# Hybrid decoder step: token rows of keys and values turned ahead of the fifth output products, key tiles 0 to 24 copied by ScalarE alone

### Which function is being tuned?

```python
def project(x, norm_g, w_in):
    z = jnp.dot(rmsnorm(x, norm_g), w_in)          # q | k | v | u, 512 columns each
...
    # samples: 1024 cached keys and values for each of 8 sequences
    q, k, v, u = project(hs, norm_mix_g[l], w_in[l])
    k_all = jnp.concatenate([cache_k[l].astype(k.dtype), k], axis=1)
    v_all = jnp.concatenate([cache_v[l].astype(v.dtype), v], axis=1)
    attn = dilated_attention_sample(q, k_all, v_all, n_buf)
    ssm_y, h_last = s5_ssm(u, h0, *ssm_p)          # h_t = a h_(t-1) + b u_t, y = Re(c h) + d u
    hs = finish_layer(hs, attn, ssm_y, *tail)      # gelu, half-GLU, output projection, experts
    k_out, v_out = k, v                            # the new key and value rows are outputs too
```

### What was edited?

The six `kv_tokens` go ahead of `c_h(4)` and `bu(6)`; `c_h(5)` and `c_h(6)` go behind later groups of key tiles. `keys(21, 25)` goes ahead of the state products of the samples, which wait for `hs`. ScalarE copies all of tiles 0 to 24; VectorE no longer copies 21 and 23, and takes its share from tile 25 on as before. `decays(7)` moves behind the copy of tile 9.

```diff
+SHARED_FROM = 24
...
@@ ScalarE
-            decays(7)
...
-            for n in range(20):
+            for n in range(25):
                 key_tile(n)
-            key_tile(20)
+                if n == 9:
+                    decays(7)
             prompt_exp(0)
-            key_tile(22)
             prompt_exp(1)
-            key_tile(24)
             prompt_out(0)
             prompt_out(1)
@@ VectorE
             prompt_maxima(0)
             prompt_maxima(1)
-            key_tile(21)
             prompt_normalise(0)
-            key_tile(23)
             prompt_normalise(1)
@@ TensorE
             def keys_evicted(upto):
-                by_act = min(upto, 20) + max(upto - 20 + 1, 0) // 2 if upto > 20 else upto
-                if upto <= 20 or upto % 2:
-                    pe.wait_ge(S["ktA"], by_act)
+                if upto <= SHARED_FROM or upto % 2:
+                    pe.wait_ge(S["ktA"], upto - max(upto - SHARED_FROM, 0) // 2)
                 else:
-                    pe.wait_ge(S["ktD"], (upto - 20) // 2)
+                    pe.wait_ge(S["ktD"], (upto - SHARED_FROM) // 2)
...
+            for n in range(6):
+                kv_tokens(n)
             c_h(4)
             bu(6)
-            for n in range(6):
-                kv_tokens(n)
             keys(0, 6)
             scores(0)
-            c_h(5)
             bu(7)
             keys(6, 11)
             scores(1)
+            c_h(5)
             keys(11, 16)
             scores(2)
-            c_h(6)
             keys(16, 21)
             scores(3)
+            c_h(6)
...
             prompt_scores(0)
             prompt_scores(1)
+            keys(21, 25)
             pe.wait_ge(S["hs"], 1)
             pe.wait_ge(S["yS_ready"], 3)
             (state products of the samples)
             ins.then_inc(S["ysps"], 1)
-            keys(21, 25)
             c_h(NPAIR - 1)
```

### Where does the old version spend its time?

The page is one execution under the profiler, slowest core; times in us unless marked ns, Lnnn a source line. Parts: engine busy times, 40 slices in busy tenths (PEclk is TensorE's granted clock), DMA queues, the critical chain, the costliest instruction groups (busy, mean ns, idle before and its releaser), DMA issues.

```text
span 1203.4 us, 29949 instructions
## 1 busy us (share of the span) xinstructions
PE 1080.9 (90%) x10891; PEld 499.4 (41%) x10891; DVE 412.9 (34%) x1244; ACT 217.5 (18%) x396; POOL 82.2 (7%) x117
## 2 busy tenths in 40 slices
PE   8997899999988899899989886999989868999885
PEld 7775554444332344334433332344434323444332
DVE  5999765532222222222222211222222212222221
ACT  3213552211111111111111100111111101111111
POOL 2179400000000000000000000000000000000000
PEclk9998999999999999989998978899999989999998
DMA  8724886948999999999999999999999999999995
GB/s 235 280 88 143 291 271 261 355 202 330 418 422 419 421 420 420 419 421 417 420 420 420 421 419 421 420 401 419 420 420 411 420 419 422 411 420 420 421 420 232
DMA packets 80884, 446.18 MB, mean 371 GB/s; under 512 B 16800, under 2 KB 18144, under 8 KB 31776
## 3 DMA queue, kind: packets, MB, share of 16 engines
q1 hardware_dynamic: 80800, 445.00, 91.6%
HBM read 442.46 MB, written 2.51 MB: 370 GB/s over the span
## 4 chain that ended last, share of the span: by engine, by line
PE 42%; SPq 24%; DMA 20%; DVE 7%; issue 4%; ACT 2%; POOL 0%; DVEq 0%; POOLq 0%; ACTq 0%
SPq L515 22%; PE ps L1757 15%; DMA ring<-in_w_moe_dram 8%; PE ps L1765 7%; DMA tmp<-in_w_moe_dram 7%; PE ps L1706 3%; PE ps L1750 2%; PE ps L1628 2%; DMA x<-in_w_moe_dram 2%; DMA uni<-in_w_moe_dram 2%; PE ps L1734 2%; PE ps L1745 1%; PE ps L1438 1%; SPq L340 1%; PE ps L1732 1%
## 5 line engine op out<-in xcount | busy, mean ns | idle before, releaser
L1757 PE MATMUL ps<-ring,uni 128*32 128x512 f32 x1800 | 218.9, 613 | 42.3 <-DMA ring<-in_w_moe_dram 29.4
L1757 PEld LDWEIGHTS ps<-ring,uni 128*32 128x32 f32 x1800 | 58.3, 110 | 193.8 <-issue 121.2
L1765 PE MATMUL ps<-ring,uni 128*32 128x256 f32 x1856 | 110.7, 381 | 13.9 <-DMA ring<-in_w_moe_dram 13.9
L1257 DVE TENSOR_SCALAR uni<-ps 128x256 f32<-128x256 f32 x51 | 21.6, 424 | 289.9 <-PE ps L1757 289.9
L1278 DVE COPY uni<-ps 128x256 f32<-128x256 f32 x50 | 21.2, 424 | 216.5 <-PE ps L1745 216.5
L817 ACT ACTIVATE uni<-uni 128x256 f32<-128x256 f32 x51 | 21.2, 416 | 400.0 <-DVE uni L1257 400.0
L817 ACT ACT_TABLE_LOAD x51 | 65.4, 1283 | 88.4 <-issue 88.4
L1706 PE MATMUL ps<-uni 128*32 128x256 f32 x1248 | 80.7, 393 | 0.6 <-DVE uni L1199 0.6
L1765 PEld LDWEIGHTS ps<-ring,uni 128*32 128x32 f32 x1856 | 55.8, 110 | 57.4 <-DMA ring<-in_w_moe_dram 19.9
L1356 PE MATMUL ps<-accT,ring 128*128 128x288 f32 x256 | 64.3, 409 | 0.6 <-issue 0.6
L1734 PE MATMUL ps<-uni 32*128 32x256 f32 x832 | 63.6, 422 | 0.0
(11 more groups left out here) (389 smaller groups left out, 1280.4 us busy)
## 6 DMA issues: line engine op xcount, KB each, us to landing
ring<-in_w_moe_dram SPq DMA_DIRECT2D x212, 1024.0 KB, 25.0
tmp<-in_w_moe_dram SPq DMA_DIRECT2D x35, 1024.0 KB, 26.6
x<-in_w_moe_dram SPq DMA_DIRECT2D x34, 1024.0 KB, 26.2
kv_rows<-in_w_moe_dram SPq DMA_DIRECT2D x18, 1024.0 KB, 26.8
w_glu<-in_w_moe_dram SPq DMA_DIRECT2D x17, 1024.0 KB, 26.5
mixer<-in_w_moe_dram SPq DMA_DIRECT2D x17, 1024.0 KB, 26.6
uni<-in_w_moe_dram SPq DMA_DIRECT2D x17, 1024.0 KB, 25.9
accT<-in_w_moe_dram SPq DMA_DIRECT2D x17, 1024.0 KB, 26.2
```

The lines of the kernel that those rows point to most:

```text
L1257: ts(glu_b, ps[:, 5, 0:NQ], LIMIT, None, ALU.min).then_inc(S["glin"], 1)
L1757: ins = mm(hidden(q), xe[:, k % 2, quarter(k // 2)], slot(turn, k)[:, :, NQ * q:NQ * q + NQ], start=False, stop=(k == 7), skip_group_check ...
L1765: ins = mm(ps[quarter(q), 7, 0:NQ], mt[:, m, quarter(k - 8)], slot(turn, k)[:, m, NQ * q:NQ * q + NQ], start=(k == 8 and m == 0), stop=(k ...
```

### How long did it take before?

| | |
|---|---|
| median of 3 runs | 1205.9 us (1205.47 to 1206.25) |
| span of the profiled execution | 1203.4 us |
| TensorE (PE) busy | 1080.9 us, 90% |
| VectorE (DVE) busy | 412.9 us, 34% |
| ScalarE (ACT) busy | 217.5 us, 18% |
| GpSimd (POOL) busy | 82.2 us, 7% |
| chain that ended last | PE 42%, SPq 24%, DMA 20%, DVE 7% |
| DMA queue q1 | 445.00 MB, 91.6% of 16 engines |

### What was expected?

GpSimd's last state half was taken to bound the stage, whose earlier end passes to the kernel's end: 1205.9 - 2.4 = 1203.5, raised to 1204.2 us for an even chance of a 1 to 3 us clock loss; range 1201.8 to 1207.3.

### What happened to the run time?

The edit hardly moved the run time (+0.26%).

The changed kernel takes 1209.5 us (median of 20 runs, 1208.2 to 1213.1) against 1206.8 us for the kernel before (20 runs, 1204.7 to 1211.1). The ratio is 1.0026, 95% interval 1.0019 to 1.0034: slower by 2.3 to 4.1 us. The profiled execution spans 1208.5 us, against 1203.4.

The account below looks back on a forecast made before the run.

Parts of the forecast that it names:

- what bounds the end of the stage: At the last output products: they need GpSimd's last state half, ready at 133.2, which neither TensorE's order nor the copies hurry.
- the size of the gain: Last output products can start at 133.2 instead of 135.58: 2.4 us gained, not 8.
- what reaches the experts passes to the end one for one: Behind the stage, expert-weight refills wait for TensorE, so an earlier end of the stage should pass wholly to the kernel's end.
- the new wait and its danger: Ahead of the last output products TensorE idles about 3.1 us, and its clock may fall as in the first hole.
- the price of the clock: Just ahead of the prompt attention: half clock over some 3 us of matmuls costs 1 to 3 us, even chance.
- the sign: Whole kernel: faster by over 0.2% has chance 0.36, within 0.2% 0.53, slower 0.11.
- the strongest way to the other side: Behind the new wait: clock falls as long as before, ten microseconds of matmuls double, about 5 us more, ending at 1208.5.
- the normalised probabilities hang on the last output products: Behind the last output products: normalised probabilities and sample maxima depend on these products and move with them.

### Why was the prediction wrong?

**Right: what bounds the end of the stage, and the size of the gain.** The prediction was that the token rows fill TensorE's wait of 4.4 us, that TensorE then comes about 6.5 us earlier to the key tiles, and that only 2.4 us of this get past GpSimd's last state half. In the profile after, the key tiles start at 101.98 instead of 108.03, though the profile was slow in its first 20 us; the token rows took 3.8 us there and not the 5.08 that the prediction put in, a length read at half clock. And the last output products start 0.14 us behind that half instead of 2.39 us: 2.25 us. With four unread products in TensorE's two new waits the gain shows in the time too: the changed kernel then takes 1203.3 us against 1207.2 for the kernel before (ratio 0.9968, 0.9955 to 0.9981), and its last output products start 2.23 us earlier.

**Right: that what reaches the experts passes to the end one for one.** In the profiles the stretch from the first refill of expert weights to the end takes 927.6 us before and 927.8 after, and 927.6 to 928.3 in the five variants that were run, however much earlier or later that refill came. Ahead of that refill there is an exception, told under "Open".

**Right in kind: the new wait and its danger.** The prediction named about 3.1 us of idleness ahead of the last output products; the profile shows 3.2 us there, and 2.0 us more ahead of the sample state products, which the prediction didn't count. It said that the clock may fall there.

**Wrong: the price of the clock, and with it the sign.** The step that failed was "half clock over some 3 us of matmuls, 1 to 3 us, an even chance". This is the main cause of the measured outcome: behind the new waits the clock fell, and it stayed low through the attention that follows. In the profile of the changed kernel the granted clock stood at 0.50 in every window from 134 to 148, about 17 us in all, and the stretch from the last output products to the first sample values took 21.4 us instead of 15.8, 5.6 us more. Less the 2.25 us gained that is 3.4 us slower; the runs have 2.7 us (interval 2.3 to 4.1). It is shown by filling the waits, with the work of the other engines left as it was: with four unread products in them the same kernel has a clock of 1.00, the stretch takes 15.8 us, and the time goes from 1209.5 to 1203.3 us. The Trainium skill ("TensorE: Matmul & The Clock Gate", section "Terms") puts the penalty at the slow time multiplied by the share of clock that is missing; by that page it would be 17 x 0.5 = 8.5 us, an estimate. This trace has less, 5.6 us. Two parts of the difference show: of the 17 us, 2.7 lie in the wait for GpSimd, where no product is slowed, and the 0.57 us that TensorE waited for VectorE ahead of the turning of the sample probabilities in the kernel before are gone at half clock.

The kernel before held the number that was wanted. Its wait of 4.4 us was followed by a clock of 0.50 until past 106, some ten microseconds, though TensorE had work from 98.3 on. The prediction quoted the fall, took its length only for the strongest way to the other side (half clock for ten microseconds, 5 us, 1208.5 us), and gave a slower kernel 11%. That way was the true one, though the fall lasted 17 us and not ten. An even chance was also too mild: the clock fell in the profiled execution of the change and in those of the two variants that kept a wait of 2.1 us or more here (token rows put back, key tiles 21 to 24 put back), and the shortest of the twenty runs of the changed kernel took 1208.2 us.

**Not in the prediction: the price depends on the place.** The kernel before paid for the fall ahead of its fifth output products only in part. With that wait filled by four unread products it takes 1204.2 us (ratio 0.9978), and its last output products start 1.8 us earlier; behind them the attention has no such slack, and there a fall costs 5.6 us. The change moved the fall from the cheap place to the dear one: its profile shows 1.00 from 90 to 132, where the kernel before had its fall, and 0.50 behind that.

**Not the cause.** Key tiles 21 to 24 ahead of the state products: with them put back the kernel takes 1210.7 us. The early token rows alone: with them put back it takes 1209.4 us, because the exponentials then start at 135.9, behind ScalarE's four copies and its table load of 1.28 us, and TensorE waits 2.1 us for the probabilities and loses its clock there. The order of ScalarE's program thus costs in that variant, but not in the change, where the probabilities are ready 1.8 us before they are wanted. The variant with the token rows put back also shows that the prediction was wrong to say that the normalised probabilities hang on the last output products: these started at 134.5, and the probabilities were ready only at 137.6.

**Open.** Between the first sample values and the first refill the stretch varies from 122.7 to 125.4 us over the seven profiles. Before and after it is the same (124.5). It goes with another fall of the clock: the kernel before, the change, and the change with ten unread products stand at half clock for about 3.4 us between 236 and 246 and take 124.5 to 125.4 us; the other four keep 1.00 there and take 122.7 to 123.3 us, among them the change with four unread products (123.3). So about 1 us of the 3.8 us between the medians 1203.3 and 1207.2 may come from elsewhere than the last output products; whether that is chance was not tried. Nor is it shown why the fall lasted 17 us here and ten in the kernel before.

### What carries over to other kernels?

When a change lets TensorE arrive earlier than the engine it waits for, ask what runs right behind the new wait: if that has no slack, count the clock loss over at least the length that the trace shows behind a wait that is there already (ten microseconds here, where 17 came), and not only over the next few matmuls. A wait that can't be removed can be filled with unread products into a free PSUM bank, sized by the duration that a trace shows for one (0.91 us for a 128x512 f32 product here): ten of them cost what they saved (ratio 1.0028), four turned 0.26% slower into 0.32% faster. Two profiles can differ in the clock of code that they share, so compare stretches between two events before comparing spans.

### What did the runs show of the hardware that was not expected?

- The low clock outlasted its cause by far: in the changed kernel, after the wait that ended at 134.85, TensorE was busy for all of 142 to 148 and still had 0.50. In the kernel before it lasted from about 96 to 106.5 for a wait of 4.4 us.
- The longer wait did not give the longer fall. With key tiles 21 to 24 put back, the clock was at half for 6.8 us around a wait of 4.41 us and for 10.2 us around one of 2.78 us; in the changed kernel it was 17 us, around waits of 2.01 and 3.19 us.
- The fall came behind shorter waits than the 4.4 us of the kernel before: behind one of 2.10 us in the profile with the token rows put back (0.94 in the window that holds its end, 0.50 in the next), while waits of 1.59 us (the kernel before) and 1.30 us (the same with its wait of 4.4 us filled), ahead of the last key tiles before these products, left the clock at 1.00.
- The same 16 projection products took 4.12 us in one execution and 6.20 us in another, with a granted clock of 1.00 and 0.66 from 10 to 20 us: a difference of 1.5 us at the state chain. It is not the change's: of four variants of the changed kernel with the same code there, three took 4.12 us.
